# Latent attention: score products of five heads split into high and low parts, transposes three tiles behind

### Which function is being tuned?

```python
def mla_queries(q_a, g_q_a, w_q_b):
    q = (rms_norm_2(q_a, g_q_a) @ w_q_b).reshape(B, T, MLA_HEADS, QK_NOPE_DIM + QK_ROPE_DIM)
...
def mla_attention(q_nope, q_rope, k_nope, k_rope, v):
    scale = (QK_NOPE_DIM + QK_ROPE_DIM) ** -0.5
...
        s = (jnp.einsum('bqhd,bkhd->bhqk', qn_b, k_nope, preferred_element_type=jnp.float32)
             + jnp.einsum('bqhr,bkr->bhqk', qr_b, k_rope, preferred_element_type=jnp.float32))
        p = jax.nn.softmax(s * scale, axis=-1).astype(v.dtype)
        return jnp.einsum('bhqk,bkhd->bqhd', p, v)
```

### What was edited?

Queries and keys of heads 0, 1, 2, 6 and 7 are rounded to fp32r high parts by ScalarE and subtracted to low parts by VectorE, and their scores are three fp32r products each; heads 3, 4 and 5 stay in fp32. The factor -sc moves into the gain of the queries, so that the row maximum becomes a minimum without a scaling of its own. The exponentials have four buffers in place of three, and transposes run three tiles behind the scores. To make room for the new parts, w_out's first half loads into the slot of the Fourier input weight (item i0) and no longer into that of item i1; the second half is split first, the first half's split is spread over later tiles.

```diff
@@ -275,8 +275,8 @@
     catT = B2.rearrange("p (c n) -> p c n", c=8)
     HTH, HTL = again("HTH", [128, 8, 512], "ring", SLOT * 2), again("HTL", [128, 8, 512], "B1")
     CTH, CTL = again("CTH", [128, 8, 512], "ring", SLOT * 3), again("CTL", [128, 8, 512], "B23")
-    WOH = [again(f"WOH{h}", [128, 8, 512], "ring", SLOT * (1 + h)) for h in range(2)]
-    WOL = [again("WOL0", [128, 8, 512], "MORE"), again("WOL1", [128, 8, 512], "ring")]
+    WOH = [again("WOH0", [128, 8, 512], "MORE"), again("WOH1", [128, 8, 512], "ring", SLOT * 2)]
+    WOL = [again("WOL0", [128, 8, 512], "ring", SLOT), again("WOL1", [128, 8, 512], "ring")]
     W1H, W1L = again("W1H", [128, 8, 384], "B23", 8192), again("W1L", [128, 8, 416], "MORE")
     W0H = [again(f"W0H{g}", [128, 8, 128], "B23", 1024 + 1024 * g if g < 3 else 7168) for g in range(4)]
     W0L = again("W0L", [128, 8, 512], "ring", SLOT)
@@ -286,6 +286,11 @@
     QB = [ring[0:96, 3, 512 * h:512 * h + 512] for h in range(8)]
     KB = [ring[0:96, 4, 768 * h:768 * h + 768] for h in range(5)] + [TO[0:96, 1024 + 768 * h:1792 + 768 * h] for h in range(3)]
     KR = KB[0][64:96, :]
+    SPLIT = (0, 1, 2, 6, 7)
+    QL = {h: again(f"QL{h}", [128, 512], "ring", SLOT * 3 + 512 * h)[0:96, :] for h in SPLIT}
+    KL = {h: again(f"KL{h}", [128, 768], *(("ring", SLOT * 4 + 768 * h) if h < 5 else ("TO", 1024 + 768 * (h - 5))))[0:96, :] for h in SPLIT}
+    QH = {h: again(f"QH{h}", [128, 512], "MORE" if h < 3 else "TO", 512 * (h % 3))[0:96, :] for h in SPLIT}
+    KH = {h: again(f"KH{h}", [128, 768], *(("MORE", 1536 + 768 * h) if h < 3 else (("TO", 3328), ("B1", 3072))[h - 6]))[0:96, :] for h in SPLIT}
     KVc = ring[:, 4, 3840:4096]
     kraw_c, kraw = TO[:, 3328:3584], TO[:, 3584:4096]
     RT = LW[:, 0:512]
@@ -298,7 +303,7 @@
     AG, FS = [TMP[:, 512:1024], TMP[:, 1024:1536]], TMP[:, 1536:2048]
     AM = [B3[0:1, 1408:1536], B3[0:1, 1536:1664]]
     PT = [B[:, 0:3072].rearrange("p (k n) -> p k n", k=6) for B in (B1, B3)]
-    E2 = [TMP[:, 768 * k:768 * k + 768] for k in range(3)]
+    E2 = [TMP[:, at:at + 768] for at in (0, 768, 1536, 3072)]
     sc = 96.0 ** -0.5
     yt = TMP[:, 1024:2048]
     XH, XL = (again(n, [128, 8, 512], "ring", SLOT * k) for n, k in (("XH", 3), ("XL", 4)))
@@ -381,11 +386,11 @@
         if i == LEAVE_TO:
             line_up.remove(NSLOT + 2)
         if i == I_OUT:
-            line_up = [where[i1], where[iw]]
+            line_up = [where[i0], where[iw]]
         if i == I_GU:
             line_up = [NSLOT + 2]
         if i == I_GU + 1:
-            line_up = [where[I_OUT], where[I_OUT + 1]]
+            line_up = [NSLOT + 3, where[I_OUT + 1]]
         k = LAST_SLOTS.get(i, line_up[0])
         line_up.remove(k)
         line_up.append(k)
@@ -458,7 +463,7 @@
                     sb_asel, sb_oT, sbn_act, sbn_mm, sbn_out, od_sq, od_rs, od_nrm, od_T, od_hi, od_lo, so_hi, so_lo, wo_hi, x1,
                     sb_o, wo_lo, wo_mm, h2_sq, h2_rs, h2_T, h2c_act, h2c_dve, lg_mm, lg_cp, lg_T,
                     unit0_in, hl_half, ms_set, rank_mm, s0_set, eg_sub, e2_sub, eg_exp, gate_set, oh_set, tbl_in, idx_set,
-                    id_in, g_in, zero_set, mod_set, rt_step]
+                    id_in, g_in, zero_set, mod_set, rt_step, pair_set]
     again_ = iter(spent)
     ft_in, rope_in, out_done = (next(again_) for n in ("ft_in", "rope_in", "out_done"))
     xo_act, xo_T, hT_dve, hT_act = (next(again_) for n in ("xo_act", "xo_T", "hT_dve", "hT_act"))
@@ -471,6 +476,7 @@
         next(again_) for n in ("gr_out", "gm_in", "gf_in", "cw_mm", "cw_cp", "fi_mm", "fi_cp", "eo_set", "fc_mm", "fc_cp", "ft_mm", "ft_cp", "fo_cp"))
     ml_s, ml_max, ml_e, ml_n, ml_T, ml_pt, ml_o, ml_cat = (
         next(again_) for n in ("ml_s", "ml_max", "ml_e", "ml_n", "ml_T", "ml_pt", "ml_o", "ml_cat"))
+    qk_hi, qk_lo = (next(again_) for n in ("qk_hi", "qk_lo"))
     wout_mm, gm_act, gm_dve, x3_act, x3n = (next(again_) for n in ("wout_mm", "gm_act", "gm_dve", "x3_act", "x3n"))
     h3_T, h3_act, h3_dve, h3_hi, h3_lo = (next(again_) for n in ("h3_T", "h3_act", "h3_dve", "h3_hi", "h3_lo"))
     w1_hi, w1_lo, w0_hi, w0_lo, ht0_hi, ht_hi, ht_lo = (
@@ -624,6 +630,7 @@
         e.dma_start(gpm, gdram[0:1].to_broadcast([128, 1024])).then_inc(gm_in, 16)
         e.wait_ge(ml_s, 32)
         load(I_GU)
+        e.wait_ge(wout_mm, 6)
         for i in range(I_GU + 1, len(items)):
             e.wait_ge(*consumed(before[i]))
             load(i)
@@ -1331,8 +1338,14 @@
             h, qt, p = i // 4, i % 4, 2 * (i % 2)
             if i >= 2:
                 e.wait_ge(ml_e, i - 1)
-            mm(e, P[p], QB[h][:, 128 * qt:128 * qt + 128], KB[h][:, 0:512], True, True)
-            mm(e, P[p + 1][:, 0:256], QB[h][:, 128 * qt:128 * qt + 128], KB[h][:, 512:768], True, True).then_inc(ml_s, 1)
+            q = slice(128 * qt, 128 * qt + 128)
+            for o, k in ((P[p], slice(0, 512)), (P[p + 1][:, 0:256], slice(512, 768))):
+                if h in SPLIT:
+                    e.wait_ge(qk_lo, SPLIT.index(h) + 1)
+                    s = three(e, o, QH[h][:, q], QL[h][:, q], KH[h][:, k], KL[h][:, k], True, True)
+                else:
+                    s = mm(e, o, QB[h][:, q], KB[h][:, k], True, True)
+            s.then_inc(ml_s, 1)
 
         def out_rows(k, h, cs):
             q = slice(128 * k, 128 * k + 128)
@@ -1346,10 +1359,10 @@
         scores(0)
         positions_mixed(3, 5)
         scores(1)
-        for i in range(35):
+        for i in range(36):
             if 2 <= i < 32:
                 scores(i)
-            if i >= 10 and i % 8 == 2:
+            if i >= 11 and i % 8 == 3:
                 m = i // 8 - 1
                 if m == 0:
                     e.wait_ge(fc_cp, 8)
@@ -1361,8 +1374,8 @@
                     for j in range(2):
                         t = mm(e, P[6 + m % 2][64 * j:64 * j + 64, :], Vv[:, c, 64 * (2 * m + j):64 * (2 * m + j) + 64], PT[j][:, c, :], c == 0, c == 5)
                 t.then_inc(ml_o, 1)
-            if 2 <= i < 34:
-                y = i - 2
+            if 3 <= i < 35:
+                y = i - 3
                 if y == 0:
                     e.wait_ge(fo_cp, 12)
                 else:
@@ -1370,11 +1383,11 @@
                 e.wait_ge(ml_n, 2 * y + 2)
                 o = psf[:, 2048:2816]
                 for c in range(6):
-                    t = e.transpose(o[:, 128 * c:128 * c + 128], E2[y % 3][:, 128 * c:128 * c + 128], ident)
+                    t = e.transpose(o[:, 128 * c:128 * c + 128], E2[y % 4][:, 128 * c:128 * c + 128], ident)
                 t.then_inc(ml_T, 1)
             if i in (32, 33):
                 h = i - 32
-                e.wait_ge(wo2_lo, 4 * h + 4)
+                e.wait_ge(wo2_lo, 8)
                 e.wait_ge(ml_e, 31)
                 out_rows(0, h, range(6))
                 e.wait_ge(ct_lo, 4)
@@ -1712,7 +1725,7 @@
 
         for n in range(3, 8):
             wo_high(n)
-        e.wait_ge(mod_set, 6)
+        e.wait_ge(mod_set, 7)
         for k in range(4):
             e.wait_ge(x1, 5 + k)
             e.activation(junk, X[:, k, :], ACT.Square, accum_out=ss[:, k:k + 1]).then_inc(h2_sq, 1)
@@ -1883,11 +1896,33 @@
             e.wait_ge(ft_mm, g + 1)
             e.activation(FS, P[b], ACT.Copy).then_inc(ft_cp, 1)
 
+        def head_high(h):
+            e.wait_ge(tu_dve, 5 * (h // 4) + 2 + h % 4)
+            if h == 6:
+                e.wait_ge(q_act, 3)
+                e.wait_ge(qr_mm, 4)
+                e.wait_ge(pos_mm, 2)
+                e.wait_ge(kr_mm, 2)
+            if h == 7:
+                e.wait_ge(q_dve, 5)
+                e.wait_ge(fi_mm, 4)
+            e.wait_ge((k_dve, k_act)[h % 2], h // 2 + 1)
+            if h == 0:
+                e.wait_ge(kr_dve, 3)
+            else:
+                e.wait_ge(kr_pool, h)
+            e.activation(QH[h], QB[h], ACT.Copy)
+            e.activation(KH[h], KB[h], ACT.Copy).then_inc(qk_hi, 1)
+
         e.wait_ge(tu_mm, 2)
+        head_high(0)
         four_rows(0, 2)
+        head_high(1)
+        head_high(2)
         four_rows(1, 4)
         e.wait_ge(tu_dve, 10)
         channel_rows(0, 5, 7)
+        head_high(6)
         four_rows(2, 2)
         sine_rows(0, 7)
         channel_rows(1, 6, 0)
@@ -1896,9 +1931,11 @@
         channel_rows(2, 5, 7)
 
         def wout_high(n):
-            h, c = n // 4, slice(2 * (n % 4), 2 * (n % 4) + 2)
+            h, c = 1 - n // 4, slice(2 * (n % 4), 2 * (n % 4) + 2)
             if n % 4 == 0:
                 e.wait_ge(slot_in[where[I_OUT + h]], landed[I_OUT + h])
+            if n == 4:
+                e.wait_ge(ml_s, 12)
             e.activation(WOH[h][:, c, :], WO2[h][:, c, :], ACT.Copy).then_inc(wo2_hi, 1)
 
         def cat_high(c, n):
@@ -1914,11 +1951,12 @@
         sine_rows(3, 5)
 
 
-        for i in range(34):
-            y = i - 2
-            if i == 10:
-                for n in range(4, 8):
-                    wout_high(n)
+        for i in range(35):
+            y = i - 3
```

(55 more changed lines are left out.)

### Where does the old version spend its time?

The page is one execution under the profiler, slowest core; times in us unless marked ns, Lnnn a source line. Parts: engine busy times, 40 slices in busy tenths (PEclk is TensorE's granted clock), DMA queues, the critical chain, the costliest instruction groups (busy, mean ns, idle before and its releaser), DMA issues.

```text
span 1399.4 us, 18711 instructions
## 1 busy us (share of the span) xinstructions
PE 1355.4 (97%) x7294; PEld 894.5 (64%) x7294; DVE 763.2 (55%) x1449; ACT 504.5 (36%) x933; POOL 69.2 (5%) x117
## 2 busy tenths in 40 slices
PE   8999999899999999999999899999999999999998
PEld 6777775685434344333333375655688999998886
DVE  5324566835343344334443475387458999996234
ACT  4125676721100100110200263376445555554232
POOL 0001120000210010001000001000001000000000
PEclk9999999999999999999999999999999999999999
DMA  9631117639999999999999933000130331333301
GB/s 359 247 152 60 60 62 301 270 119 362 383 424 425 422 425 424 425 426 423 423 424 428 363 75 120 16 1 1 61 121 1 121 120 68 116 121 136 120 31 60
DMA packets 33200, 304.27 MB, mean 217 GB/s; under 512 B 6299, under 2 KB 6619, under 8 KB 11352
## 3 DMA queue, kind: packets, MB, share of 16 engines
q1 hardware_dynamic: 30312, 299.36, 53.0%
q0 software_dynamic: 2272, 3.53, 0.7%
q10 hardware_dynamic: 528, 0.18, 0.1%
HBM read 302.62 MB, written 4.26 MB: 219 GB/s over the span
## 4 chain that ended last, share of the span: by engine, by line
PE 83%; DVE 7%; DMA 6%; ACT 1%; issue 1%; POOL 1%; DVEq 0%; SPq 0%; ACTq 0%
PE ps L58 79%; DMA ring<-in_w 3%; DMA B<-in_w 3%; PE ps L1373 2%; DVE LL L2156 1%; DVE TMP L2254 1%; PE ps L1090 1%; PE ps L1046 1%; DVE LH L2257 1%; POOL TMP L645 1%; PE ps L734 0%; DMA X<-in_x 0%; DVE FL L2156 0%; DVE TFL L2156 0%; PE ps L754 0%
## 5 line engine op out<-in xcount | busy, mean ns | idle before, releaser
L58 PE MATMUL ps<-ring,B 128*64 128x512 f32 (+3 forms) x592 | 138.9, 588 | 1.3 <-DMA ring<-in_w 1.2
L1753 ACT ACTIVATE TMP<-ps,MISC 64x512 f32<-64x512 f32 x28 | 19.2, 684 | 263.3 <-PE ps L58 263.3
L58 PE MATMUL ps<-B 128*64 128x512 f32 (+5 forms) x408 | 101.9, 553 | 1.2 <-DMA B<-in_w 0.6
L2531 DVE TENSOR_TENSOR X<-ps,X 128x512 f32<-128x512 f32 x112 | 69.5, 683 | 54.3 <-PE ps L58 54.3
L58 PE MATMUL ps<-TFH,FH 128*128 128x256 f32 x320 | 90.8, 284 | 1.6 <-DVE FL L2156 1.3
L58 PE MATMUL ps<-TFL,FH 128*128 128x256 f32 x320 | 90.5, 283 | 0.0
L58 PE MATMUL ps<-TFH,FL 128*128 128x256 f32 x320 | 90.5, 283 | 0.0
L58 PEld LDWEIGHTS ps<-ring,B 128*64 128x64 f32 (+1 forms) x592 | 41.5, 137 | 71.2 <-issue 67.6
L2156 DVE TENSOR_TENSOR UL<-ring,UH 128x1024 fp32r<-128x1024 f32 x32 | 39.2, 1224 | 68.1 <-ACT UH L1532 53.1
L58 PE MATMUL ps<-ring,TMP 128*64 128x512 f32 x288 | 64.8, 594 | 5.1 <-DMA ring<-in_w 4.3
L58 PE MATMUL ps<-XH,FH 128*128 128x256 f32 x240 | 68.1, 284 | 0.7 <-ACT TMP L2051 0.7
(11 more groups left out here) (441 smaller groups left out, 3054.4 us busy)
## 6 DMA issues: line engine op xcount, KB each, us to landing
ring<-in_w SPq DMA_DIRECT2D x52, 2048.0 KB, 28.8
B<-in_w SPq DMA_DIRECT2D x28, 2048.0 KB, 27.3
ring<-in_w_ada SPq DMA_DIRECT2D x12, 2048.0 KB, 8.4
MORE<-in_w SPq DMA_DIRECT2D x10, 2048.0 KB, 25.9
ring<-in_w_in SPq DMA_DIRECT2D x6, 2048.0 KB, 12.5
TO<-in_w SPq DMA_DIRECT2D x6, 2048.0 KB, 18.0
MORE<-in_w_gu SPq DMA_DIRECT2D x5, 2048.0 KB, 8.2
ring<-in_w_gu SPq DMA_DIRECT2D x5, 2048.0 KB, 8.6
```

The lines of the kernel that those rows point to most:

```text
L58: return e.matmul(o, l, r, start=first, stop=last, skip_group_check=True)
L1753: e.activation(SL, P[2 + x % 2][64:128, :], ACT.Silu, scale=TAB[64:128, x, 2:3] if x >= 4 else 1.0).then_inc(up_sl, 1)
L2531: e.tensor_tensor(xs, P[h if k % 2 else 6 + h], xs, ALU.add).then_inc(cm_add, 1)
```

### How fast was the old version?

| what | value |
|---|---|
| median of the runs | 1401.51 us |
| the profiled execution's own time, its span | 1401.16 us, 1399.4 us |
| busy over the span: PE, PEld, DVE, ACT, POOL | 97%, 64%, 55%, 36%, 5% |
| chain that ended last: PE, DVE, DMA, ACT | 83%, 7%, 6%, 1% |
| granted TensorE clock | 0.998 |
| 885 to 903 us (18.00): PE, DVE, ACT busy | 17.11, 6.16, 6.72 us |
| 903 to 911 us (8.00): PE, DVE, ACT busy | 6.78, 6.94, 4.16 us |
| 911 to 989 us (78.00): PE, DVE, ACT busy | 76.76, 63.13, 57.01 us |
| row maxima (128x768), 32 of them, first and last start | 903.5 and 986.9 us, 958 ns each |
| one tile in the loop: six transposes start, scores start, next transposes start | 984.74, 985.42, 986.85 us |
| fastest slices of the page, DMA | 422 to 428 GB/s |

### What happened to the run time?

The kernel now needs 0.79% more time.

The kernel after took 1412.61 us, median of four runs (1411.22 to 1415.11), against 1402.2 us before in the same comparison. The ratio on record is 1.0079, 95% interval 1.0067 to 1.0092 (the two medians alone give 1.0074). It is slower, and outside the predicted range.

A forecast was written before the change was run, and what follows sets the result against it. The prediction took TensorE and VectorE, passing one score tile back and forth, to bound the loop, with the load delaying its start: 1401.5 + 6.5 - 5 = 1403.0 us, 8 times in 10 between 1396.5 and 1407.5.

The forecast's parts named there:

- The late load: Before the score loop: w_out's second load lands about 906.4 us, so the last position products start 6.5 us later.
- The loop's gain of 5 us: Score loop: 20 tiles gain about 0.27 us, 12 tiles 0.08, together 6.4 us; splits inside leave 5 us.
- The per-tile estimates: Score loop, split heads: TensorE needs 1.76 us a tile, VectorE about 1.8, against 2.1 us in undisturbed tiles before.
- the price of the splits: Inside the loop: head 7's split, 1.6 us on VectorE, and spread output-weight splits cut 6.4 us to 5.
- The splits ahead of the loop: Between input products: splits of heads 0, 1, 2 and 6 fill ScalarE and VectorE idle time and cost nothing.
- The way out that it named: Before the loop: second load lands with the first, near 902 us; full 6.4 us gain, about 1397 us; no separate chance.

### Why was the prediction wrong?

The main cause of the 1412.61 us is the place of one load. The change puts w_out's first half into the slot of the Fourier input weight, which is free only behind the last input product; the second half is issued behind it in program order, and ScalarE now rounds the second half first. It waits 8.29 us for that transfer, TensorE idles 6.13 us behind ScalarE and then works at a granted clock of 0.50, 1.2 in place of 2.4 GHz, for about 12 us. With only the order of the two loads swapped the kernel took 1401.86 us; with only the late load added to the kernel before, 1411.60 us.

- **The late load: mechanism and wait right.** The prediction said that the second load would land near 906.4 us and hold back the last position products by 6.5 us. ScalarE's rounding started at 906.28, the products 6.17 us later than before, and with TensorE kept busy the wait cost 6.6 us. The estimate was one load's 8.1 us plus 4.9 us for the transfer queued ahead of it at 425 GB/s. The two loads were issued together at 893.43 and the second one's reader was released 12.85 us later; in the kernel before with the late load, the load issued first landed after 7.9 us, as one alone does, and the one issued 0.4 us behind it after 12.4. The Trainium skill, "DMA: Bandwidth & Descriptors", section "Queues, rings and completion order", says that each DMA engine consumes one ring's descriptors in order; these two landings agree.
- **The clock: a term that the sum lacked.** The prediction priced the wait as idle time alone. After 6.13 us without work TensorE took 2.08 us in place of 1.03 for the position products, and its granted clock stayed at 0.50 until about 922 us. Idle time filled with unread products held the clock at 1.00 and took 1408.51 us, 4.1 us less. The Trainium skill, "TensorE: Matmul & The Clock Gate", section "HAM oscillation — how this bites in real kernels", describes a kernel whose TensorE waits for DMA and comes back at the low clock; the trace agrees, with 0.50 behind the wait.
- **The loop's gain of 5 us: mis-sized, it was nothing.** The prediction gave the loop 6.4 us and took off 1.4 for the splits inside it. The per-tile estimates held: with the splits out of the way, split heads took 1.86 us a tile (911.64 to 924.69 over seven) and fp32 heads 2.01 (932.09 to 946.18 over seven) against 2.10 before, where the prediction had about 1.83 and 2.0; how much of this came from the products, how much from the later transposes and how much from the scaling that is gone was not tried. What failed is the price of the splits. Before, VectorE's subtractions of w_out and of the Fourier channels ran while TensorE made value products, some 5 us each time, and cost nothing: the three tile intervals with value products took 7.40 us each, with one to three subtractions in them. The change put four of w_out, two of the channels and the last head's split between ordinary tiles, where VectorE has at most some 0.4 us of idle time: a tile with one of the six subtractions took 2.73 us, and the tile behind it, which catches up, 1.59 to 1.69. So, from the fifth tile on, the 24 tile intervals without value products summed to 50.6 us after and 50.3 before. With only the load mended, moving the splits under the value products, ScalarE's roundings with them, brought those intervals from 50.5 to 46.6 us and the kernel from 1401.86 to 1398.10 us: the splits cost 3.8 us, where the prediction had 1.4. With only the load mended the kernel was level with the kernel before (1.0006, 0.9997 to 1.0016). In its trace the first four tile intervals gained 1.5 us (9.4 in place of 10.9), the three with value products lost 0.8 (23.0 in place of 22.2), and the tail lost 1.2. So of the 5 us the splits took 2.4 more than was allowed for them, the intervals with value products 0.8 and the tail 1.2; about 1 us of the miss is not placed.
- **The tail: not in the sum.** From the last tile's row minimum to the last copy of value products it took 19.7 us in place of 18.5, and 19.7 as well in the kernels with the loads swapped and with the splits moved. One transposed tile more remains at the end, and TensorE idles 0.99 us for ScalarE's copy of it ahead of the last value products, where it did not idle before; that this extra tile is the cause is read from the traces and was not tried by itself.
- **The splits ahead of the loop cost nothing**, as said: the products behind the last input product started at 893.24 us against 893.12.

In sum the prediction had +6.5 for the load and -5 for the loop, 1403.0 us; the runs show +10.7 for the load and, within the measurement, nothing for the rest. The clock's 4.1 us and the loop's 5 us make up 9.1 of the 9.6 us by which 1403.0 was missed. The way out that it named, a load that lands with the first, did not occur.

### What carries over to other kernels?

When a change moves a buffer, read off for each load which reader frees its new slot, in which order the queue issues it, and which engine waits for it first: here swapping two lines of issue order was worth 10.7 us, more than all the arithmetic of the change. Price a wait of the matmul engine as its idle time plus the slower products behind it. Work moved from a stretch where an engine waits into tiles where it has little idle time is not free, however well it is spread: here seven tiles got 8.3 us of VectorE work (six subtractions at 1.14 us and one head's split at 1.47), the tiles behind them caught up in part, and 3.8 us were left as the price.

### What did the runs show of the hardware?

The low clock outlasted the wait: behind 6.13 us of idle time TensorE was busy for 12.48 of the next 12.60 us, by the records, and still showed 0.50 in this stretch; from 922 us on it showed 1.00. In the kernel before with the late load, 5.92 us of idle time were followed by 2.08 us for the same products; the granted clock was 0.50 from 909.4 to 916 us and 1.00 again from 918 us. With idle time filled with unread products the clock stayed at 1.00; so the wait of some 6 us cost here 4.1 us more than itself (1412.61 against 1408.51 us).
